# Decoder trunk step: the products of constants on TensorE are left out

## What was changed

The helper and all its calls are removed. No semaphore, wait or other instruction changes.

```diff
-        def idle_products(pe, count, bank):
-
-            for _ in range(count):
-                pe.matmul(ps[:, bank, :], ident, const("ones")[:, 0:512], start=True, stop=True)
...
                 mm.then_inc(lg_turned, 1)
-                idle_products(pe, 5, 4)
                 pe.wait_ge(both_ready, 2)
...
                 mm.then_inc(src_done, 1)
-                idle_products(pe, 2, 4)
                 pe.wait_ge(more_ready, 1)
...
                 turn_rows(pe, 0, 0)
-                idle_products(pe, 1, 4)
                 for p in range(STATIC):
                     s = p % SLOTS
-                    if p == STATIC - 2:
-                        idle_products(pe, 2, 7)
                     pe.wait_ge(xt_kept, p + 1)
...
             def pe_(pe):
-                idle_products(pe, 7, 5)
                 for n in range(3):
                     flip(pe, n)
-                    idle_products(pe, 1, 5)
                 pe.wait_ge(wg_in, 80)
```

## The program it belongs to

```
xp = xp + mixer(rmsnorm(xp, norm_mix[layer]))        # layer 0: forgetting attention, layer 1: mLSTM
xp = xp + hier_moe(rmsnorm(xp, norm_ffn[layer]), ...)

def hier_moe(h, w_group, b_group, w_router, b_router, w_gate, w_up, w_down):
    g_sel = argmax(x @ w_group + b_group)
    top_v, top_i = top_k(e_logits[g_sel], 2)
    gates = ...                                      # one weight for each row and expert
    hg = einsum('nd,edf->nef', x, w_gate)
    hu = einsum('nd,edf->nef', x, w_up)
    act = silu(hg) * hu * gates[:, :, None]
    return einsum('nef,efd->nd', act, w_down)
```

## The kernel as it stood

| what | value |
|---|---|
| median of 3 runs | 1403.59 us (1403.37 to 1405.62) |
| profiled execution | 1403.18 us, its span 1401.2 us |
| TensorE matmul busy | 1232.1 us, 88% |
| products of constants (L196) | 60 records, 35.1 us busy |
| mean granted TensorE clock | 0.954 |
| HBM traffic | 252 GB/s over the span |

### Profiler output for the unedited kernel

One profiled execution on the slowest core, in us unless ns is written; L12 is line 12 of the kernel. 1 busy time (PEld: TensorE's weight loads), 2 busy tenths in 40 slices (PEclk: granted clock), 3 DMA queues, 4 the chain that ended last, 5 costly groups with the idle time before them and its releaser, 6 DMA issues.

```text
span 1401.2 us, 16227 instructions
## 1 busy us (share of the span) xinstructions
PE 1232.1 (88%) x6277; PEld 653.9 (47%) x6277; DVE 370.7 (26%) x793; ACT 246.6 (18%) x572; POOL 214.5 (15%) x268
## 2 busy tenths in 40 slices
PE   7999998889899899788867999999799899888880
PEld 5764575556644533333324764445564533333330
DVE  4231003544411611111115400111630532111115
ACT  2000004653302100000003200012520301000011
POOL 2300002322100011111001000211940011111102
PEclk9999999999999999989998999999999999999995
DMA  8310504859967689999958132212149679999965
GB/s 287 103 47 22 190 5 133 269 179 346 365 247 318 237 331 420 419 420 419 412 217 291 33 103 50 80 55 69 46 151 364 247 254 416 419 420 420 418 271 210
DMA packets 103677, 339.97 MB, mean 243 GB/s; under 512 B 21454, under 2 KB 40082, under 8 KB 79786
## 3 DMA queue, kind: packets, MB, share of 16 engines
q1 hardware_dynamic: 88456, 302.84, 56.9%
q0 software_dynamic: 14848, 35.94, 7.1%
q10 hardware_dynamic: 290, 0.07, 0.0%
HBM read 322.18 MB, written 31.31 MB: 252 GB/s over the span
## 4 chain that ended last, share of the span: by engine, by line
PE 52%; SPq 22%; DMA 8%; DVE 7%; issue 4%; POOL 3%; ACT 2%; POOLq 2%; PEldq 1%; PEld 0%; DVEq 0%; ACTq 0%
SPq L1116 11%; PE ps L1838 8%; SPq L1138 6%; PE ps L1326 6%; PE ps L1251 6%; PE ps L468 4%; PE ps L446 4%; PE ps L1789 4%; SPq L1124 3%; DMA moe_wd<-in_moe_w_down 3%; PE ps L1344 3%; DMA fox_arena<-negs_rows 2%; PE ps L361 2%; PE ps L758 1%; PE ps L776 1%
## 5 line engine op out<-in xcount | busy, mean ns | idle before, releaser
L1326 PE MATMUL ps<-moe_gu,rows 128*64 128x512 f32 x1024 | 247.1, 638 | 54.1 <-DMA moe_gu<-in_moe_w_up 50.9
L1326 PEld LDWEIGHTS ps<-moe_gu,rows 128*64 128x64 f32 x1024 | 82.2, 146 | 198.7 <-issue 190.0
L1613 DVE TENSOR_TENSOR turned<-turned,ps 128x256 f32<-128x256 f32 x32 | 13.5, 421 | 305.4 <-ACT turned L1429 305.4
L1210 POOL DMA_INDIRECT expert_rows<-turned,moe_row x32 | 32.1, 1004 | 392.0 <-ACT turned L1439 359.4
L1344 PE MATMUL ps<-moe_wd,moe_rowsel 128*64 128x512 f32 x352 | 80.4, 598 | 2.9 <-DMA moe_wd<-in_moe_w_down 2.9
L1429 ACT ACTIVATE turned<-ps 128x256 f32<-128x256 f32 x32 | 12.3, 384 | 303.1 <-PE ps L1326 303.1
L468 PE MATMUL ps<-turned,fox_arena 128*128 128x288 f32 x256 | 62.3, 406 | 0.0
L446 PE MATMUL ps<-fox_arena,turned 128*128 128x512 f32 x128 | 56.0, 593 | 2.9 <-issue 2.9
L1838 PE MATMUL ps<-mwblk,turned 128*128 128x512 f32 x128 | 56.0, 594 | 1.5 <-DVE vaug L2041 1.5
L1838 PE MATMUL ps<-m_arena,turned 128*128 128x512 f32 x128 | 55.7, 593 | 0.7 <-ACT m_arena L1928 0.7
L361 PE MATMUL ps<-turned,fox_arena 128*128 128x288 f32 x224 | 55.2, 406 | 0.0
(11 more groups left out here) (365 smaller groups left out, 1689.8 us busy)
## 6 DMA issues: line engine op xcount, KB each, us to landing
moe_gu<-in_moe_w_gate SPq DMA_DIRECT2D x56, 1024.0 KB, 21.7
moe_gu<-in_moe_w_up SPq DMA_DIRECT2D x56, 1024.0 KB, 23.5
moe_wd<-in_moe_w_down SPq DMA_DIRECT2D x44, 1024.0 KB, 24.7
rows<-in_moe_w_down SPq DMA_DIRECT2D x20, 1024.0 KB, 22.8
fox_arena<-in_cache_v POOLq DMA_DIRECT2D x32, 512.0 KB, 10.3
fox_arena<-in_fox_w_in SPq DMA_DIRECT2D x6, 2048.0 KB, 10.2
fox_arena<-in_cache_k SPq DMA_DIRECT2D x20, 512.0 KB, 8.3
moe_gu<-in_moe_w_gate SPq DMA_DIRECT2D x16, 512.0 KB, 10.8
```

The lines of the kernel that those rows point to most:

```text
L1326: mm = pe.matmul(ps[h, 2 + p % 2, :].rearrange("s (k f) -> s k f", k=2), xT[:, c, h], gu[s][:, half, :, c, :], start=(c == 0), stop=(c == ...
```

## On the chip

Slower: a run takes 0.71% more time than it did.

| | before | after |
|---|---|---|
| median | 1403.49 us (4 runs, 1403.37 to 1405.62) | 1414.21 us (4 runs, 1412.62 to 1415.35) |
| ratio | | 1.0071, 95% interval 1.0052 to 1.0091 |
| profiled execution, its span | 1403.18 us, 1401.2 us | 1415.35 us, 1413.5 us |
| mean granted TensorE clock | 0.954 | 0.934 |

The kernel is slower by 10.7 us (by the interval, 7.3 to 12.8 us).

The account below looks back on a forecast made before the run. The prediction took weights to bound the expert part, with DMA engines always busy. It summed 1403.6 + 9 (two layers of 4.5) + 0.5 to about 1413 us, range 1405.5 to 1418.5.

Parts of the forecast that it names:

- The products shorten no chain, they keep the clock: Constants stand in TensorE's pauses; removing them shortens no chain but brings the low clock for most of the routing stretch.
- The delay is carried whole by the weight stream: Expert part: delaying half of the first gate and up products moves the whole weight stream and the layer's end.
- the DMA engines nearly idle in the routing ahead: Routing ahead of the experts: DMA share 0.14, against 1.00 at 408 GB/s once the first expert pair is under way.
- The sum for a routing: Each layer's routing and first gate and up products: at most 6.1 us slower, taken as 4.5; two layers make 9 us.
- the ten ranking products: In each layer's routing: at half speed they cost 1.4 us more.
- The transposes: Row transposes in each layer's routing: at half speed they cost 1.2 us more.
- The first gate and up group: Start of each layer's experts: its first half costs up to 3.5 us more at half speed; clock may rise within.
- The mixer's start: Ahead of the second mixer: first long group waits for DMA, already slow (6.19 against 4.09 us); shifted rise costs 0.5 us.
- The last pairs: Two products near the last expert pairs fill a wait for weights; a slower pair is nearly hidden: 0.
- The other side: Rival: clock granted much as before, transposes start up to 1 us earlier, about 1402 us; chance within 0.2% 0.14.

## Looking back

### Why the prediction was right, and which of its terms were off

The main cause of the 10.7 us is the low TensorE clock in the two routings. With the routing's products of constants kept as they were, a routing took 30.6 us (mean of the six in three traces); with all of the routing's taken out it took 35.5 us (six in three other traces), 4.8 us more for each layer and 9.7 us in all. With only the routing's products taken out the kernel was 13.3 us slower (8.0 to 18.5).

- **The products shorten no chain, they keep the clock.** Right. Taking them out let nothing start earlier. Pauses of 5.1 and 4.1 us opened. The granted clock fell to 0.50 (1.2 GHz) within the first, was at 0.50 throughout the second, and rose only inside the first gate and up group. The Trainium skill, page "TensorE: Matmul & The Clock Gate", section "HAM oscillation — how this bites in real kernels", describes it for waits on DMA: the array falls back to half rate in the wait and each burst behind it starts cold. Here VectorE's steps do the same, and groups took 2.47, 1.97 and 8.51 us that took 1.38, 1.16 and 7.09 before.
- **The delay is carried whole by the weight stream.** Right. The weights of the fourth pair of experts are asked for when half of the first pair's gate and up products are done. In layer 0 they were asked for 6.1 us later, and the layer's last products began 5.8 us later (1.9 us of this came from ahead of the routing, where nothing was changed). In nine traces the experts of layer 0 took 220.5 to 221.0 us whatever the routing ahead took (29.4 to 35.9 us). With the first pair held back by five more products, at full clock in layer 0, the routing took 33.0 us against 29.4 in the trace whose routing ran at the same clock, 3.6 us more, the experts did not shrink, and the kernel was 11.1 us slower (6.9 to 15.3). The stream ran at 414 GB/s (512 to 552 us of the kernel after). The prediction also had the DMA engines nearly idle in the routing ahead, from one window (share 0.14); from 478 to 482 us of the kernel before their share was 1.02 at 424 GB/s. The fourth pair's weights cannot use such time, as they wait for the buffer. The Trainium skill, page "DMA: Bandwidth & Descriptors", section "Where 436 GB/s comes from", puts the ceiling of the ports at 435 GB/s; with 414 GB/s in this trace, little is left to catch up with.
- **The sum for a routing was 4.5 us, taken from at most 6.1.** Measured 4.8 us. The ranking stage came to the 1.4 us of the forecast (start of the routing to the row selection: 11.71 us against 10.30), but the ten ranking products, which were to cost all of it, cost 1.1 us, and two products ahead of them, not in the sum, 0.4. The transposes cost 0.8 instead of 1.2. The last row selection, not in the sum either, cost 1.0 us (2.33 us against 1.35), partly hidden behind the gather. The first gate and up group cost 1.4 to 2.8 us instead of up to 3.5, as the clock rose within it. So the terms missed on both sides, and that 4.5 came so near to 4.8 is partly luck.
- **The mixer's start was taken as slow already, for 0.5 us.** This is the term that was mis-sized. The kernel before had 6.19 us for the first gate group in the one trace at hand, but three of five traces with those products had 4.09. In the mean of the traces the stage is 0.9 us longer without them. With only those products out, the timed runs gave 3.4 us (1.0 to 5.8), and with those and the last pairs' out 4.1 us (1.1 to 7.0). These times do not add up with the rest: the routing's alone gave 13.3 us, and everything together 10.7 and, measured again, 7.5. So the price of this stage stays open. One execution was read as if it were the rule.
- **The last pairs: 0.** Right in the traces: from the second pair to the last down products of layer 1 it took 222.3 to 223.5 us in three traces without the two products there, and 222.3 to 224.0 in six with them. In the kernel after, one of the last gate and up groups took 9.66 us in place of 7.09, and the whole stretch was 223.5 us against 223.4 before.
- **The other side, an unchanged clock with about 1402 us,** did not happen in any of the six routings without products (34.6 to 35.9 us, against 30.4 in the kernel before).

### What to carry to other kernels

A product of constants in a pause of TensorE is worth what the clock gives to the next groups, if the first of them starts a stream that nothing can catch up with; in pauses in front of a stage that waits for DMA it was worth less here (0.9 us by the traces, 1.0 to 5.8 us by the timed runs). Before crediting or removing one, follow the first real group behind it to what it releases, here a weight buffer, and read that group's length in several executions. Compare stage by stage, since the clock also moves stages that the change does not touch.

### What the runs showed that was not expected

The clock falls in some executions and not in others, in code that is the same in all these kernels. After the same pause of 2.9 us near 95 us, the same 32 products took 13.97, 15.55 and 17.03 us in the kernel before, the kernel after and the one with only the routing's products out:

```profile
95.27 13.97 PE L446 MATMUL ps<-fox_arena,turned 128*128 128x512 f32 x32 [2.89 <-issue]
```
```profile
96.17 15.55 PE L441 MATMUL ps<-fox_arena,turned 128*128 128x512 f32 x32 [2.90 <-issue]
```
```profile
96.09 17.03 PE L446 MATMUL ps<-fox_arena,turned 128*128 128x512 f32 x32 [2.90 <-issue]
```

Windows of before and of after from 96 to 98 us show the clock at 1.00 and at 0.50:

```profile
96.00:98.00 2.00, 2.00 (x6) 0.84 (x5) 0.49 (x1) 0.00 (x0) 0.00 (x0) 1.00 0.07 11
```
```profile
96.00:98.00 2.00, 1.83 (x2) 0.84 (x3) 1.24 (x2) 0.00 (x0) 0.00 (x0) 0.50 0.00 0
```

Such places put the start of the first routing anywhere between 469.9 and 475.8 us. They may well be behind the spread of the unchanged kernel (1399.4 to 1408.8 us in 25 executions), though only one of its executions has a trace. The Trainium skill, page "TensorE: Matmul & The Clock Gate", section "What's actually happening", says that the same kernel shows different counts of slow products from run to run. These traces agree: in two of the kernel after, the first gate and up group of layer 0 took 8.51 and 9.78 us.

Products of constants don't secure the clock either: with all of the routing's in place and only the mixer's and the last pairs' taken out, one routing of layer 1 took 32.8 us instead of 30.4.
